# A choice of tokens that reads PSUM, and a last gate finished in two blocks

## The edit

In the choice, the first round of the search for the largest values reads the PSUM bank itself, and the marking writes its result to SBUF; the copy goes. The idle products after the two transposes go from 20 to 25 and from 3 to 5 (each is two passes). In the last gate, the fourth tile is made as two blocks of 128 features in two banks, each with its own signals. VectorE scales and clamps a block between the steps of its neighbours. The squares of the last two blocks are not added on VectorE; TensorE sums each by itself. Idle products stand in TensorE's queue between the first sum and the second, and ahead of the last one.

```diff
+        last_bank = lambda j: B_of["wpg", 3] if j == 0 else B[0]
...
-            for c in range(4):
-                sigmoid(tp2[c % 2], "ple", c)
-                if c:
-                    e.wait_ge(*v_x.at("ple", c - 1))
-                    e.activation(sqb[:, 2 * c - 2:2 * c, :], XX[:, 2 * c - 2:2 * c, :], ACT.Square).then_inc(*a_step("fin", c - 1))
-            e.wait_ge(*v_x.at("ple", 3))
-            e.activation(sqb[:, 6:8, :], XX[:, 6:8, :], ACT.Square).then_inc(*a_step("fin", 3))
+            def squares_of(c):
+                e.wait_ge(*v_x.at("ple", c))
+                e.activation(sqb[:, 2 * c:2 * c + 2, :], XX[:, 2 * c:2 * c + 2, :], ACT.Square).then_inc(*a_step("fin", c))
+
+            def square_of(k):
+                e.wait_ge(*v_x.at("last", k - 6))
+                e.activation(sqb[:, k, :], XX[:, k, :], ACT.Square).then_inc(*a_step("fin", k))
+
+            sigmoid(tp2[0], "ple", 0)
+            sigmoid(tp2[1], "ple", 1)
+            squares_of(0)
+            sigmoid(tp2[0], "ple", 2)
+            sigmoid(tp2[4][:, 0:256], "last", 0)
+            squares_of(1)
+            squares_of(2)
+            sigmoid(tp2[5][:, 0:256], "last", 1)
+            square_of(6)
+            square_of(7)
...
-            e.tensor_copy(w16, B[5][0:16, 0:256]).then_inc(*v_left("aff"))
-            e.wait_ge(*v_left.now())
+
             for r in range(4):
-                e.max(m8[0:16, 8 * r:8 * r + 8], w16).then_inc(*v_step())
+                values_in = w16 if r else B[5][0:16, 0:256]
+                e.max(m8[0:16, 8 * r:8 * r + 8], values_in).then_inc(*v_step())
                 e.wait_ge(*v_step.now())
-                e.match_replace(w16, m8[0:16, 8 * r:8 * r + 8], w16, -1.0).then_inc(*v_step())
-                e.wait_ge(*v_step.now())
+                e.match_replace(w16, m8[0:16, 8 * r:8 * r + 8], values_in, -1.0).then_inc(*(v_step() if r else v_left("aff")))
+                e.wait_ge(*(v_step.now() if r else v_left.now()))
...
+            def take_block(j):
+                x = tp2[4 + j][:, 0:256]
+                e.wait_ge(*p_proj.at("wpg", 3, j))
+                e.tensor_tensor(x, last_bank(j)[:, 0:256], rs3, ALU.mult).then_inc(*v_left("last", j))
+                e.wait_ge(*v_left.now())
+                e.tensor_scalar(x, x, -43.0, None, ALU.max).then_inc(*v_clamp("last", j))
+
+            def gated_block(j):
+                x, k = tp2[4 + j][:, 0:256], 6 + j
+                e.wait_ge(*a_sig.at("last", j))
+                e.tensor_tensor(x, x, pp0[:, 256 * k:256 * k + 256], ALU.mult).then_inc(*v_step())
+                e.wait_ge(*v_step.now())
+                e.tensor_tensor(XX[:, k, :], XX[:, k, :], x, ALU.add).then_inc(*v_x("last", j))
+
+            def squares_added(c):
+                e.wait_ge(*a_step.at("fin", c))
+                e.tensor_tensor(sqb[:, 2 * c, :], sqb[:, 2 * c, :], sqb[:, 2 * c + 1, :], ALU.add).then_inc(*v_mid("fin", c))
+
...
+            take(0)
+            gated(0)
+            take(1)
+            gated(1)
+            squares_added(0)
+            take(2)
+            take_block(0)
+            gated(2)
+            take_block(1)
+            gated_block(0)
+            squares_added(1)
+            squares_added(2)
+            gated_block(1)
...
-            keep_on(20)
+            keep_on(25)
...
-            keep_on(3)
+            keep_on(5)
...
-            for c in range(1, 4):
+            for c in range(1, 3):
                 two("wpg", c, NO["wpg", c], hh_, hl_, None)
                 left[UNIT_BANK["wpg", c]] = v_left.at("ple", c)
+
+            n = NO["wpg", 3]
+            for j in range(2):
+                bank((UNIT_BANK["wpg", 3], 0)[j])
+                mm3(last_bank(j)[:, 0:256], n, half(j), hh_, hl_).then_inc(*p_proj("wpg", 3, j))
+            p_proj.name("tile", n)
             bank(5)
-            for c in range(4):
+            e.wait_ge(*v_mid.at("fin", 0))
+            e.matmul(B[5][:, 0:256], ones, sqb[:, 0, :], start=True, stop=False)
+            keep_on(6, 4)
+            for c in (1, 2):
                 e.wait_ge(*v_mid.at("fin", c))
-                mm = e.matmul(B[5][:, 0:256], ones, sqb[:, 2 * c, :], start=c == 0, stop=c == 3)
-            mm.then_inc(*p_sum("fin"))
+                e.matmul(B[5][:, 0:256], ones, sqb[:, 2 * c, :], start=False, stop=False)
+            e.wait_ge(*a_step.at("fin", 6))
+            e.matmul(B[5][:, 0:256], ones, sqb[:, 6, :], start=False, stop=False)
+            keep_on(1, 4)
+            e.wait_ge(*a_step.at("fin", 7))
+            e.matmul(B[5][:, 0:256], ones, sqb[:, 7, :], start=False, stop=True).then_inc(*p_sum("fin"))
```

More of the change, by code:

```diff
@@ L1456, in vector, with take @@
             rs_2 = rs3.rearrange("p (o t) -> p o t", o=1).broadcast_to([128, 2, 256])
+            def take(c):
+                x = tp2[c % 2]
+                e.wait_ge(*p_proj.at("wpg", c))
+                if c >= 2:
+                    e.wait_ge(*v_x.at("ple", c - 2))
+                e.tensor_tensor(x.rearrange("p (h t) -> p h t", h=2), B_of["wpg", c].rearrange("p (h t) -> p h t", h=2), rs_2, ALU.mult).then_inc(*v_left("ple", c))
+                e.wait_ge(*v_left.now())
+                e.tensor_scalar(x, x, -43.0, None, ALU.max).then_inc(*v_clamp("ple", c))
             def gated(c):
                 x = tp2[c % 2]
-                e.wait_ge(*v_left.at("ple", c))
-                e.tensor_scalar(x, x, -43.0, None, ALU.max).then_inc(*v_clamp("ple", c))
                 e.wait_ge(*a_sig.at("ple", c))
@@ L1465, in gated @@
                 e.tensor_tensor(pair(XX, c), pair(XX, c), x, ALU.add).then_inc(*v_x("ple", c))
-            e.wait_ge(*a_norm.at("ple"))
-            for c in range(4):
[L1469 to L1478, removed]
+            def take_block(j):
+                x = tp2[4 + j][:, 0:256]
+                e.wait_ge(*p_proj.at("wpg", 3, j))
+                e.tensor_tensor(x, last_bank(j)[:, 0:256], rs3, ALU.mult).then_inc(*v_left("last", j))
+                e.wait_ge(*v_left.now())
+                e.tensor_scalar(x, x, -43.0, None, ALU.max).then_inc(*v_clamp("last", j))
[8 more added lines that the diff above has]
+                e.tensor_tensor(sqb[:, 2 * c, :], sqb[:, 2 * c, :], sqb[:, 2 * c + 1, :], ALU.add).then_inc(*v_mid("fin", c))
+            e.wait_ge(*a_norm.at("ple"))
+            take(0)
[11 more added lines that the diff above has]
+            gated_block(1)
             e.wait_ge(*a_norm.at("fin"))
@@ L1974, in tensor, with second @@
             p_exp.name("last")
-            second(e, left, bank, next_bank, two, wide, half)
-        def second(e, left, bank, next_bank, two, wide, half):
+            second(e, left, bank, next_bank, two, mm3, wide, half, keep_on)
+        def second(e, left, bank, next_bank, two, mm3, wide, half, keep_on):
             yh, yl = (lambda k: YH[:, k, :]), (lambda k: YL[:, k, :])
```

## The program it belongs to

```python
aff = softmax(h @ router_w)                       # 256 tokens x 16 experts
gate, idx = lax.top_k(swapaxes(aff, 1, 2), cap)   # cap = 32 tokens for each expert
xs = h[bidx, idx]                                 # then two products up, one down, per expert
...
ple_gate = sigmoid(rms_norm(x, norm_ple_g) @ w_ple_gate)
x = x + ple_gate * (p @ w_ple_proj)
return rms_norm(x, norm_final_g)
```

## Where the time went without the edit

| what | value |
|---|---|
| median of three runs | 1581.47 us (1580.65 to 1581.77) |
| the profiled execution, its own time | 1579.04 us |
| its span in the trace | 1577.2 us |
| TensorE busy, share of the span | 77% |
| VectorE, ScalarE busy | 35%, 27% |
| chain that ended last: DMA, TensorE, VectorE, ScalarE | 51%, 38%, 6%, 3% |
| longest pieces of that chain | weight transfers of the experts, 21%, 15%, 14% |
| HBM traffic | 518.66 MB read, 330 GB/s over the span |

### Its profile

One profiled execution on the slowest core, in us unless ns is written; L12 is line 12 of the kernel. 1 busy time (PEld: TensorE's weight loads), 2 busy tenths in 40 slices (PEclk: granted clock), 3 DMA queues, 4 the chain that ended last, 5 costly groups with the idle time before them and its releaser, 6 DMA issues.

```text
span 1577.2 us, 18662 instructions
## 1 busy us (share of the span) xinstructions
PE 1214.4 (77%) x8170; PEld 740.6 (47%) x8170; DVE 556.5 (35%) x805; ACT 419.0 (27%) x536; POOL 30.1 (2%) x37
## 2 busy tenths in 40 slices
PE   4999999998756566665656666666556899999997
PEld 1877899943211111111112111111112779999996
DVE  3788776421101101101101101101101496676665
ACT  3665656222100000000000000000000454366544
POOL 0012000000000000000000000000000000000000
PEclk7999999999788877869878868878878999999998
DMA  9645858499999999999999999999999745455550
GB/s 363 213 152 198 310 205 332 162 388 427 421 428 428 427 428 427 428 427 429 427 428 428 427 428 427 428 428 428 427 428 428 254 136 178 143 186 187 187 187 27
DMA packets 118577, 520.92 MB, mean 330 GB/s; under 512 B 7249, under 2 KB 85073, under 8 KB 90721
## 3 DMA queue, kind: packets, MB, share of 16 engines
q1 hardware_dynamic: 118352, 519.64, 82.5%
q10 hardware_dynamic: 144, 0.09, 0.0%
HBM read 518.66 MB, written 1.05 MB: 330 GB/s over the span
## 4 chain that ended last, share of the span: by engine, by line
DMA 51%; PE 38%; DVE 6%; ACT 3%; issue 2%; SPq 1%; DVEq 0%; ACTq 0%
DMA pair<-in_wu 21%; PE B L1564 15%; DMA pair<-in_wd 15%; DMA pair<-in_wg 14%; PE B L1568 7%; PE B L1924 5%; PE B L1964 2%; DVE wslot_r L904 1%; DMA wslot<-in_w_in 1%; PE B L1654 1%; PE B L1906 1%; ACT whi L497 1%; PE B L1540 1%; PE B L1891 1%; PE B L1945 0%
## 5 line engine op out<-in xcount | busy, mean ns | idle before, releaser
L1924 PE MATMUL B<-pair,xs 128*32 128x512 f32 x2048 | 317.5, 748 | 203.4 <-DMA pair<-in_wu 127.4
L1924 PEld LDWEIGHTS B<-pair,xs 128*32 128x32 f32 x2048 | 63.5, 124 | 422.8 <-issue 186.5
L1964 PE MATMUL B<-pair,hidT 128*32 128x512 f32 x1008 | 169.4, 806 | 101.7 <-DMA pair<-in_wd 94.8
L1964 PEld LDWEIGHTS B<-pair,hidT 128*32 128x32 f32 x1008 | 32.3, 129 | 220.6 <-DMA pair<-in_wd 145.3
L904 DVE TENSOR_TENSOR wslot_r<-wslot,whj 128x2048 fp32r<-128x2048 f32 x52 | 118.8, 2287 | 35.3 <-ACT whj L497 35.3
L497 ACT ACTIVATE whj<-wslot 128x2048 fp32r<-128x2048 f32 x52 | 99.3, 1912 | 93.8 <-PE B L1568 88.0
L1564 PE MATMUL B<-hnh,whj 128*128 128x256 f32 x496 | 122.6, 285 | 0.0
L1564 PE MATMUL B<-hn_r,whj 128*128 128x256 f32 x496 | 121.5, 283 | 0.0
L1207 DVE SCALAR_TENSOR_TENSOR x<-B,mod,x 128x256 f32<-128x256 f32 x128 | 55.9, 479 | 163.1 <-PE B L1906 163.1
L1234 DVE COPY ye<-B 128x512 f32<-128x512 f32 x16 | 11.1, 692 | 287.8 <-PE B L1964 287.8
L1227 DVE TENSOR_TENSOR hid<-sgm,B 128x512 f32<-128x512 f32 x16 | 11.0, 687 | 259.2 <-PE B L1924 259.2
(11 more groups left out here) (450 smaller groups left out, 1827.9 us busy)
## 6 DMA issues: line engine op xcount, KB each, us to landing
pair<-in_wg SPq DMA_DIRECT2D x64, 2048.0 KB, 41.6
pair<-in_wu SPq DMA_DIRECT2D x64, 2048.0 KB, 40.8
pair<-in_wd SPq DMA_DIRECT2D x63, 2048.0 KB, 40.7
wslot<-in_w_in SPq DMA_DIRECT2D x58, 1024.0 KB, 5.2
aslot<-in_ada_w SPq DMA_DIRECT2D x20, 1024.0 KB, 7.4
wslot<-in_ada_w SPq DMA_DIRECT2D x4, 1024.0 KB, 9.2
wslot<-in_w_out SPq DMA_DIRECT2D x4, 1024.0 KB, 6.9
wslot<-in_wa SPq DMA_DIRECT2D x4, 1024.0 KB, 5.1
```

The source lines that it names most:

```text
L1924: mm = e.matmul(B[b][32 * j:32 * j + 32, :], XS[x // 8][:, k, 32 * (x % 8):32 * (x % 8) + 32], tile_at_page(t)[:, 512 * j:512 * j + 512], ...
L1964: mm = e.matmul(B[3 + db][32 * c:32 * c + 32, :], hidT[:, 128 * c + 32 * j:128 * c + 32 * j + 32], v2(tile_at_page(t + c // 2))[:, c % 2, ...
```

## A guess before measuring

The prediction took one chain through VectorE, ScalarE and TensorE after the last gate tile to set the end. Saving 2.55 us there and about 0.2 us in the choice, together 2.75 us, gave 1578.7 us, range 1577.4 to 1580.2.

## Measured

New time over old: 0.9972, so close to no change.

| | before | after |
|---|---|---|
| median of seven runs, us | 1581.47 (1578.24 to 1582.15) | 1575.93 (1575.45 to 1577.43) |
| the profiled execution, its own time, us | 1579.04 | 1575.93 |
| span of that execution, us | 1577.2 | 1574.1 |

The two medians lie 5.5 us apart. The ratio over all these runs is 0.9972, with a 95% interval of 0.9963 to 0.9981: 4.4 us of 1581, between 3.0 and 5.9. The two spans differ by 3.1 us only. So the timed gain has a part that the two traces show and a part that they don't, and the second part is the question of the experiments.

A forecast was written before the change was run, and what follows sets the result against it.

The forecast's parts named there:

- the interleaved last gate: End of the program: the first final block is through before the second arrives; ScalarE starts at 1567.9, 2.55 us saved.
- The choice of tokens: In the choice: a copy of 0.41 us goes, more idle passes hold the transposes; about 0.2 us is left.
- the longer row of idle products: In the choice: 50 idle passes instead of 40 end near 321.25 us and hold the transposes that began at 321.50.
- The sum: Whole kernel: tail and choice together save 2.75 us, 0.17%, giving 1578.7 us.
- The idle products ahead of the sums in the last gate: Last gate: twelve passes at 0.116 us fill most of TensorE's wait, so the last sum should run at the full clock.
- the last sum runs at the full clock: Last gate, TensorE: the last sum at the full clock takes about 0.6 us.
- VectorE's two adds of squares: Last gate: the other block and two adds of squares hold VectorE until 1565.85, counted from the read at 1563.28.
- the small shift: Start of the experts: the choice's gain reaches the end only as far as the weight transfers also start earlier.
- The rival: Low clock stays, four sums queue at 1.04 us each; shifted experts cost the weight stream some 3 us: 1584.7 us, slower 0.06.

## Review

### Why the prediction was wrong

The prediction was 1578.7 us, within 0.2% of before, with a range down to 1577.4; measured were 1575.93 us and, by the ratio of all runs, a gain of 4.4 us (3.0 to 5.9). The main cause of the gain was named rightly: the interleaved last gate. From the first read of the last gate bank to the start on the finished sum the traces show 4.36 us instead of 7.18, and with the last gate's part of the change alone the kernel took 0.9977 of the time before (0.9967 to 0.9987). Three steps failed, and a fourth was too small.

**The choice of tokens was sized as if the clock were always up.** This is the term that failed, as far as the runs show. The prediction counted 0.2 us: a copy of 0.41 us goes, and the longer row of idle products holds the transposes of the ranks back a little. In the profiled executions it is 0.30 us, so that reading was sound for an execution like the profiled one, whose granted clock is 1.00 through the choice. With the choice's part of the change alone the kernel took 0.9992 of the time before, 1.3 us less (2.7 less to 0.2 more), an interval that still holds 0.2 us. Another profiled execution with the old choice showed what that one did not: after the same 1.35 us in which TensorE waits for the ranks, the clock fell to 0.50, the first gathers took 3.06 us instead of 1.97, and the choice cost 1.63 us more. With the old choice three profiled executions showed the clock 1.00, 1.00 and fallen; with the longer row of idle products five of five showed 1.00. Only lengthening that row, with the copy kept, made the kernel 1.7 us faster (0.3 to 3.2), though its profiled path through the choice was 10.51 us, that of before. So the added idle products, which the prediction booked as a hindrance, gain time. That they do it by closing the gap is argued and not shown: in the one fall that was seen, the clock was still 1.00 for about 2 us behind the gap. Taking all sixty idle passes of the choice, old and new, out of the whole change let the clock fall in a wait of 5.38 us and gave back the whole gain (1.0002 of before).

The Trainium skill's page "TensorE: Matmul & The Clock Gate", in its part on the clock gate, says that the point at which the clock rises, once matmuls have begun, moves from run to run of one kernel. What moved in the choice here is a fall, in the middle of the kernel: the same rows ran at 1.00 in two executions and at 0.50 in a third.

**The sum mixed two executions.** The prediction took the difference of rows from a profiled execution of 1579.04 us off a median of 1581.47 us. The profiled execution was 2.43 us under the median of its kernel, and that of the changed kernel took the very time of its median, 1575.93 us. Of the 2.8 us between forecast and measurement this is 2.4; the sizes of the two terms make up the other 0.4. So most executions of the kernel before had something that the profiled one lacked, and the changed kernel's had less of it. A fall of the clock in the choice accounts for 1.63 us where it happens. How many executions have it isn't known: three with the old choice were seen in a trace. Part of the distance can be chance, as the medians of the kernel before in the later sessions were 1580.36 to 1580.84 us.

**The idle products ahead of the sums in the last gate were given a merit that they don't have.** The prediction had them keep the clock up. Without these fourteen passes the kernel took 0.9972 of the time before (0.9960 to 0.9983), as with them; TensorE idled for 1.54 us, the clock stayed at 1.00 and the last sum took the same 0.70 us. That the last sum runs at the full clock was right; it did so without them, with the wait cut by the interleaving from 4.24 us to 1.54.

**The last gate was sized 0.27 us too small:** 2.55 us forecast (its own times give 2.56), 2.82 measured in the traces. Its mechanism was right: the first block is through before the second arrives, and the last sum runs at the upper clock. The term that was off is VectorE's two adds of squares, which were to hold it until 2.57 us after the first read of the last bank; they overlapped (0.75 us for both) and were done after 2.22 us, level with the sigmoid.

That the rest of the kernel would take the small shift without loss was right: from the second gathers to the last group of weight products the traces have 907.42 us before and 907.15 after, and from there to the last gate the same distance to 0.01 us. The rival, a weight stream that loses some 3 us by the shift, didn't come.

What stays open: 2.82 and 0.30 us are shown on the path. The other 1.3 us of the timed 4.4 fit the clock in the choice, by the one fall that was seen and by the kernel with only more idle products, but the share of executions isn't measured, and how much of a fall's 1.63 us reaches the end isn't shown. Executions also differ ahead of the choice, in what no edit touches: it started between 315.18 and 317.79 us in nine traces, and why isn't known. The clock at the last expert's products also differs between executions (1.92 and 3.57 us for the same group), and raising it on purpose moved neither kernel's median (0.9999 on the kernel before).

### What to carry to other kernels

Compare the profiled execution's own time with the median before its rows are taken off the median: 2.4 us of 1581 was nearly as much as the change was expected to bring. Cut both traces at the same rows, also ahead of what was changed, before a difference of whole times is put down to the change: here the start of the choice alone differed by up to 2.6 us. A wait of TensorE on the path that shows a clock of 1.00 may cost more in the next execution; price the stretch behind it at both levels, here 10.51 and 12.14 us. Idle products are worth their place only where a wait can cost the clock: without any of the sixty passes in the choice the whole gain was gone, without the fourteen in the last gate none was.

### What the runs showed of the hardware

The length of one wait didn't tell whether the clock falls. In the choice it stayed at 1.00 behind a wait of 1.35 us in two executions and fell in the gathers behind it in a third. At the last expert of the kernel before it stayed up behind waits of 1.89 and 2.05 us, and in another execution the products behind 1.95 us ran at 0.50. In the old last gate it fell within a wait of 4.24 us, and in another execution it was still 1.00 at the end of 4.25 us. Behind 1.54 us in the new last gate it stayed up in the one execution seen. The search for the eight largest values of 16x256 took 0.42 us from PSUM and from SBUF. Two independent adds of 128x256 in a row took 0.75 us on VectorE, where one alone took 0.42.
